# Transposes of the next block by DMA in the mixer, and part of the gated sum on GpSimd

## The edit

In the tiles past the first (m > 0), the four blocks of the next stage's input are no longer transposed by TensorE and copied by ScalarE: SyncE's queue transposes each from hbuf into hT by DMA, once VectorE has written it, and the next stage waits for all four. In all mixers GpSimd adds the attention branch's products (n = 4 to 7 and 12 to 15) to the accumulator in place of VectorE. VectorE's output gate of the first half (gated_out) is spread in another way over chunks 4 to 7, and ScalarE copies the first block's transposed probabilities before the exponentials of the second.

```diff
--- before.py
+++ after.py
@@ -115,6 +115,7 @@
     return plan, phase
 
 
+ATTENTION = (4, 5, 6, 7, 12, 13, 14, 15)
 AHEAD = ()
 NEXT_AT = (17, 18, 19, 21)
 NEXT_BANK = (0, 1, 2, 0)
@@ -303,6 +304,7 @@
         x_in = [sem(f"x_in{i}") for i in range(NX)]
         y_out = [sem(f"y_out{i}") for i in range(NX)]
         gain_in = [sem(f"gain_in{i}") for i in range(NG)]
+        turned = sem("turned")
 
         gplan = gain_plan(ntiles)
         chunks = {f: hidden_chunks(f) for f in (1, 2)}
@@ -352,6 +354,9 @@
         def y_fill(u, b):
             n = u * NB + b
             return y_out[n % NX], 16 * (n // NX + 1)
+
+        def turned_fill(stage, u):
+            return turned, 64 * (2 * (u // 2 - 1) + (1 if stage == "mix" else 2))
 
         def trailing(kv, f, i):
 
@@ -426,6 +431,13 @@
                         load_gain(gain_no(m, "pre2"))
                     if i == phase[m, "mix", 1] + 4:
                         load_gain(gain_no(m, "post2"))
+                    for h in range(2):
+                        if m and i == phase[m, "mix", h] + 20:
+                            nx = ("mix", 2 * m + 1) if h == 0 else ("ffn2", 2 * m)
+                            for b in range(NB):
+                                sp.wait_ge(dve_done, V["hb", nx[0], nx[1], b])
+                                c0 = (U if h == 0 else 0) + b * 128
+                                sp.dma_start_transpose(out=hT[:, :, c0:c0 + 128], in_=hbuf[:, b, :]).then_inc(turned, 16)
                     if i == phase[m, 2] + 4:
                         load_gain(gain_no(m, "final"))
                         if m + 1 < ntiles:
@@ -487,11 +499,22 @@
                 pool.tensor_tensor(out=mixedT[:, g, :], in0=other[:, 16:n], in1=pT_ext[:, g, 16:n],
                                    op=ALU.subtract).then_inc(pool_done, G.tick("mixed", u, g))
 
-            sums_due = {}
+            def attention_sum(u, n):
+
+                pool.wait_ge(dve_done, V["gate", u, n])
+                pool.wait_ge(dve_done, V["macc", u, n // 8, 0, n % 4])
+                acc = macc[n // 8][:, n % 4, :]
+                pool.tensor_tensor(out=acc, in0=acc, in1=sigt[:, n % 2, :], op=ALU.add).then_inc(
+                    pool_done, G.tick("attention", u, n))
+
+            sums_due, attention_due = {}, {}
             for m in range(ntiles):
                 for h in range(2):
                     sums_due[phase[m, "mix", h] + 7] = (2 * m + h, (0, 1))
                     sums_due[phase[m, "mix", h] + 8] = (2 * m + h, (2, 3))
+                    for jg in range(2):
+                        attention_due[phase[m, "mix", h] + 14 + 4 * jg] = (2 * m + h, (8 * jg + 4, 8 * jg + 5, 8 * jg + 6))
+                        attention_due[phase[m, "mix", h] + 16 + 4 * jg] = (2 * m + h, (8 * jg + 7,))
             for i, slab in enumerate(plan):
                 if i >= NSLOT:
                     pool.wait_ge(pe_done, P["slab used", i - NSLOT])
@@ -517,6 +540,10 @@
                     u, gs = sums_due[i]
                     for g in gs:
                         window_sums(u, g)
+                if i in attention_due:
+                    u, ns = attention_due[i]
+                    for n in ns:
+                        attention_sum(u, n)
 
 
         def pe_program(pe):
@@ -529,6 +556,13 @@
 
             def mm(out, lhsT, rhs, start, stop):
                 return pe.matmul(out, lhsT=lhsT, rhs=rhs, start=start, stop=stop)
+
+            def block_in(stage, u, b):
+
+                if u >= 2 and (stage, u % 2) in (("mix", 1), ("ffn2", 0)):
+                    pe.wait_ge(*turned_fill(stage, u))
+                else:
+                    pe.wait_ge(act_done, A["hT", stage, u, b])
 
             def transposes(stage, u, b, bank):
 
@@ -579,7 +613,7 @@
                     if kv and g in (3, 4):
                         n += 1
                 for b in range(NB):
-                    pe.wait_ge(act_done, A["hT", st, u0, b])
+                    block_in(st, u0, b)
                 for i, (h, g, j) in enumerate(chunks[f]):
                     jj = j - groups(f)[g][0]
                     ia, ca, ib, cb = no[g]
@@ -757,7 +791,7 @@
 
 
                 for b in range(NB):
-                    pe.wait_ge(act_done, A["hT", "mix", u, b])
+                    block_in("mix", u, b)
                 if u == 0:
                     pe.wait_ge(wpool_in, 32)
                     pe.wait_ge(dve_done, V["wfu"])
@@ -1024,7 +1058,7 @@
                     if 16 <= n < 23:
                         up_gate(n + 1)
                     up_map(n)
-                    if n in NEXT_AT:
+                    if m == 0 and n in NEXT_AT:
                         b = NEXT_AT.index(n)
                         if b < 2:
                             after("rso", u, 1, b)
@@ -1035,7 +1069,12 @@
                         tr_next(b, NEXT_BANK[b])
 
                 def free_0(b):
-                    after(*(("hT", *nx, 3), ("hT", *nx, 1), ("hT", *nx, 2), ("sig", u, 23))[b])
+                    if m == 0:
+                        after(*(("hT", *nx, 3), ("hT", *nx, 1), ("hT", *nx, 2), ("sig", u, 23))[b])
+                    elif b == 2:
+                        pe.wait_ge(dve_done, V["oT", u, 7])
+                    else:
+                        after(*(("rso", u, 1, 0), ("rso", u, 1, 1), (), ("sig", u, 23))[b])
 
                 def free_1(b):
                     if b % 2 == 0:
@@ -1308,8 +1347,8 @@
                 pooled(0, 3)
                 pooled(1, 4)
                 pooled(2, 0)
+                probs(0, 1)
                 exps(1, 6, 7)
-                probs(0, 1)
                 pooled(3, 5)
                 value(0, 0, 4)
                 value(1, 0, 3)
@@ -1369,7 +1408,9 @@
 
                 def gate_sigmoid(n):
                     act.wait_ge(pe_done, P["z", u, n])
-                    if n >= 2:
+                    if n - 2 in ATTENTION:
+                        act.wait_ge(pool_done, G["attention", u, n - 2])
+                    elif n >= 2:
                         act.wait_ge(dve_done, V["gate used", u, n - 2])
                     act.activation(out=sigt[:, n % 2, :], in_=bk[(6, 4, 3)[n % 3]][:], func=AF.Sigmoid).then_inc(
                         act_done, A.tick("sig", u, n))
@@ -1396,7 +1437,7 @@
                 rstd_x(nx, un, 0, 4, 0)
                 for n in range(11, 24):
                     gate_sigmoid(n)
-                    if n - 1 in NEXT_AT:
+                    if m == 0 and n - 1 in NEXT_AT:
                         next_hT(NEXT_AT.index(n - 1))
                 for b in range(NB):
                     square_out("mix", u, 0, b)
@@ -1680,13 +1721,9 @@
                         return
                     dve.tensor_tensor(out=sigt[:, n % 2, :], in0=sigt[:, n % 2, :], in1=by[:], op=ALU.mult).then_inc(
                         dve_done, V.tick("gate", u, n))
-                    dve.wait_ge(dve_done, V["gate", u, n])
-                    dve.wait_ge(dve_done, V["macc", u, jg, step - 1, jj])
-                    if step == 1:
-                        dve.tensor_tensor(out=acc, in0=acc, in1=sigt[:, n % 2, :], op=ALU.add).then_inc(
-                            dve_done, V.tick("gate used", u, n))
-                        V["macc", u, jg, step, jj] = V.n
-                    else:
+                    if step == 2:
+                        dve.wait_ge(dve_done, V["gate", u, n])
+                        dve.wait_ge(pool_done, G["attention", u, 8 * jg + 4 + jj])
                         dve.tensor_tensor(out=mergedT[:, jg * 4 + jj, :], in0=acc, in1=sigt[:, n % 2, :],
                                           op=ALU.add).then_inc(dve_done, V.tick("gate used", u, n))
                         V["merged", u, jg * 4 + jj] = V.n
@@ -1715,16 +1752,13 @@
                 for c in range(4, 8):
                     state(c)
                     gate(2 * c - 6)
-                    if c == 4:
-                        gated_out(0, 0)
-                    if c == 7:
-                        gated_out(0, 1)
+                    if c != 6:
+                        gated_out(0, (0, 1, 0, 2)[c - 4])
                     take_o(u, c, bk[2])
                     gate(2 * c - 5)
                 gate(10)
-                gated_out(0, 2)
+                gated_out(0, 3)
                 gate(11)
-                gated_out(0, 3)
                 for n in range(12, 24):
                     gate(n)
                     if n < 16:
```

## The program it belongs to

```python
h  = rms_norm(x, mix_pre_g)
q, k, v, g_out, f_low, p_in, xq, gates = split(h @ w_in)
y_a = (rms_norm(gla_chunked(q, k, v, log_a)) * silu(g_out)) @ w_up_gla   # recurrence over 64-frame chunks
y_b = multiscale_pool(p_in) @ w_up_pool
y_c = memory_cross_attention(xq, mem) @ w_up_xattn
gt = sigmoid(gates)
merged = gt[0] * y_a + gt[1] * y_b + gt[2] * y_c
x = x + rms_norm(merged @ w_o)
```

## Where the time went without the edit

| | before |
|---|---|
| median of 3 runs | 3248.98 us (3246.27 to 3713.15) |
| the profiled execution | 3247.74 us |
| its span, slowest core | 3246.1 us |
| spans of the eight cores | 3226.2 to 3246.1 us |
| granted TensorE clock, mean of a core | 0.995 to 0.997 |
| busy: TensorE / VectorE / ScalarE / GpSimd | 97% / 41% / 40% / 12% |
| DMA, mean | 143 GB/s |

### Its profile

One profiled execution on the slowest core, in us unless ns is written; L12 is line 12 of the kernel. 1 busy time (PEld: TensorE's weight loads), 2 busy tenths in 40 slices (PEclk: granted clock), 3 DMA queues, 4 the chain that ended last, 5 costly groups with the idle time before them and its releaser, 6 DMA issues.

```text
span 3246.1 us, 47374 instructions; the slowest of 8 cores (3226.2 to 3246.1 us)
## 1 busy us (share of the span) xinstructions
PE 3161.1 (97%) x16192; PEld 1483.8 (46%) x16192; DVE 1318.6 (41%) x1897; ACT 1284.0 (40%) x2473; POOL 383.2 (12%) x520
## 2 busy tenths in 40 slices
PE   6999999999999999999999999999999999999998
PEld 3444444444444444444444444444444444444443
DVE  3115555522421556542331246563133225656313
ACT  4115637412411565641241255653133127474313
POOL 0002112000000312100000030300000003030000
PEclk9999999999999999999999999999999999999999
DMA  9998993877533333322362333332254243434223
GB/s 201 196 249 191 213 245 98 190 168 186 184 129 115 133 130 137 130 91 104 123 205 81 130 130 136 131 127 103 76 176 155 75 146 111 163 104 149 79 88 133
DMA packets 76121, 463.63 MB, mean 143 GB/s; under 512 B 9072, under 2 KB 9328, under 8 KB 32240
## 3 DMA queue, kind: packets, MB, share of 16 engines
q0 software_dynamic: 52992, 354.84, 38.3%
q1 hardware_dynamic: 22896, 105.76, 9.3%
HBM read 446.28 MB, written 72.35 MB: 160 GB/s over the span
## 4 chain that ended last, share of the span: by engine, by line
PE 83%; DVE 5%; DMA 4%; ACT 4%; issue 4%; POOL 0%; DVEq 0%; SPq 0%; ACTq 0%; POOLq 0%
PE ps L531 81%; PE ps L537 1%; DMA wring<-w_in 1%; DMA wscr<-wring 1%; DVE state L1664 1%; DMA xres<-x 1%; ACT uT L1267 1%; DVE satmp L1681 1%; DMA wring<-w_o 1%; DMA y<-xres 0%; DVE uT L1739 0%; ACT satmp L1374 0%; DVE hbuf L1701 0%; ACT dump L1084 0%; DVE uT L1562 0%
## 5 line engine op out<-in xcount | busy, mean ns | idle before, releaser
L531 PE MATMUL ps<-hT,wring 128*128 128x512 bf16 x8704 | 1944.1, 381 | 7.1 <-DMA wring<-w_in 5.6
L531 PEld LDWEIGHTS ps<-hT,wring 128*128 128x128 bf16 x8704 | 845.0, 98 | 1018.9 <-issue 40.1
L531 PE MATMUL ps<-wring,uT 128*128 128x512 bf16 x3328 | 725.0, 380 | 2.8 <-DMA wring<-w_o 2.8
L1497 DVE TENSOR_TENSOR uT<-satmp,ps 128x512 bf16<-128x512 f32 x352 | 241.9, 688 | 911.5 <-PE ps L531 867.0
L1126 ACT ACTIVATE satmp<-ps 128x512 f32<-128x512 f32 x352 | 209.6, 597 | 848.0 <-PE ps L531 847.8
L531 PEld LDWEIGHTS ps<-wring,uT 128*128 128x128 bf16 x3328 | 325.4, 98 | 393.7 <-issue 5.6
L503 POOL DMA_DIRECT2D wring<-wscr x307 | 163.0, 531 | 2279.1 <-PE ps L531 2170.2
L1077 ACT ACTIVATE dump<-ps 128x512 bf16<-128x512 f32 x192 | 114.7, 598 | 473.1 <-PE ps L531 469.6
L1443 DVE TENSOR_TENSOR ybuf<-ps,gbuf 128x512 f32<-128x512 f32 x192 | 132.1, 691 | 402.0 <-ACT dump L1077 399.0
L1374 ACT ACTIVATE satmp<-ps 128x512 f32<-128x512 f32 x192 | 112.1, 593 | 178.3 <-PE ps L531 115.4
L1432 DVE SCALAR_TENSOR_TENSOR hbuf<-xres,rsx,gbuf 128x1024 bf16<-128x1024 f32 x96 | 119.7, 1280 | 94.4 <-ACT rsx L1105 88.0
(11 more groups left out here) (116 smaller groups left out, 1818.0 us busy)
## 6 DMA issues: line engine op xcount, KB each, us to landing
wring<-wscr POOLq DMA_DIRECT2D x245, 1024.0 KB, 5.7
wscr<-wring SPq DMA_DIRECT2D x47, 1024.0 KB, 15.2
wring<-w_in POOLq DMA_DIRECT2D x35, 1024.0 KB, 18.3
wring<-wscr POOLq DMA_DIRECT2D x28, 768.0 KB, 4.6
wring<-wscr POOLq DMA_DIRECT2D x34, 512.0 KB, 4.2
xres<-x SPq DMA_DIRECT2D x32, 512.0 KB, 8.1
y<-xres SPq DMA_DIRECT2D x32, 512.0 KB, 5.3
wring<-w_out POOLq DMA_DIRECT2D x8, 1024.0 KB, 15.5
```

The source lines that it names most:

```text
L531: return pe.matmul(out, lhsT=lhsT, rhs=rhs, start=start, stop=stop)
L1497: dve.tensor_tensor(out=uT[:, j, h * U:(h + 1) * U], in0=satmp[:, i % 2, :], in1=psb[(base + 2 * (i % 3) + 1) % 8][:], op=ALU.mult).then_i ...
```

## A guess before measuring

TensorE was taken to bound the kernel, busy 3161.1 of 3246.1 us. The terms summed as 3249 - 10.8 - 12 - 1 = 3225 us; the forecast was 3226 us, range 3206 to 3265 us.

## Measured

The kernel needs nearly the same time, 0.46% less.

| | before | after |
|---|---|---|
| median, 20 runs each | 3252.77 us | 3239.54 us |
| ratio to before, 95% interval | | 0.9954 (0.9935 to 0.9972) |
| the profiled execution | 3247.74 us | 3238.11 us |
| its span, slowest core | 3246.1 us | 3236.6 us |
| busy: TensorE / VectorE | 3161.1 / 1318.6 us | 3150.3 / 1308.9 us |

The change is worth 15 us of 3253 (interval 9 to 21): faster, by well under 2%. In some executions the cores of one die had a lower granted clock and took up to 580 us longer; ratios leave these executions out, the plain medians do not.

The account below looks back on a forecast made before the run.

Parts of the forecast that it names:

- Transposes: 10.8 us: Six of eight mixers lose four groups of eight TensorE transposes, 0.45 us each in the chain: 24 x 0.45 = 10.8 us.
- The transposing DMAs fit unseen: Before the next stage, four DMAs in a row have about 34 us, over 8 us each, so they should cost nothing.
- the rival of a DMA several times slower, 12 or 25 us each: Next stage starts late six times: about 3600 us at 25 us each, 3280 at 12; slower by over 2%: 0.14.
- Additions and output gate: 12 us: Eight VectorE additions less per mixer return most of TensorE's 2.5 us waits: some 1.5 us in all eight, 12 us.
- Probabilities copied first: 1 us: In the mixers, moving the eviction of the probabilities gives 0 to 3 us, counted as 1.

## Review

### Why the prediction was nearly right, and what it missed

3226 us was forecast, 23 us below before; measured were 3239.54 us, 15 us below by the ratio of 0.9954 to 3252.77 us. Direction and range held; the gain was about two thirds of the forecast. The range, 3206 to 3265 us, also holds no gain at all and says little of the terms, which are judged one by one here.

**The main cause.** Each of the six mixers past the first tile went from 164.4 us (two of them 164.7) to 161.4 us, 18.6 us in all. 1.8 us of each is TensorE's transposes, shown by a kernel with the DMA transposes alone (162.6 us). 1.2 us is VectorE's relief, shown by the changed kernel with all additions back on VectorE (162.6 us again) and by the one with the transposes back on TensorE (163.2 to 163.5 us). Of this some 4 us is lost in the first mixer (181.3 us on average with the additions on GpSimd, 177.0 us without), which leaves 14 us of the 15 measured.

**Transposes: 10.8 us. Right.** The step was 24 groups of eight at 0.45 us of the chain. TensorE's busy time fell by 10.8 us. With the DMA transposes alone the six mixers lost 6 x 1.8 = 10.8 us, 0.3 us more in two of them, and the median span of cores at a granted clock of 0.994 or more fell by 10.2 us.

**The transposing DMAs fit unseen. Nearly right.** The row of the page after, and the answer for that line on the slowest core:

```profile
hT<-hbuf SPq DMA_TRANSPOSE x24, 5.8
...
L440 SPq DMA_TRANSPOSE hT<-hbuf x24: 1217/1358/2488, 1220.6 to 2973.5; - x24
...
DMA to landing us min/median/max: 3.1/5.8/26.4
```

The step was that each transposing DMA has over 8 us, so that none is waited for. The median was 5.8 us, so the rival of a DMA several times slower, 12 or 25 us each, did not happen. (Its price for 12 us, 3280 us, was too low by the forecast's own figures: four in a row would be 14 us over the 34 us that they have, six times, or some 3310 us.) But one took 26.4 us. It made TensorE wait once, 4.0 us, and two more cores waited 3.6 and 5.1 us in the same mixer, which took 165 to 167 us there and not 161.4. In another execution of the same kernel two cores waited 4.6 and 4.7 us in this mixer again. The wait costs more than itself: the granted clock fell to 0.50 behind the 4.0 us, the lower of its two levels (1.2 and 2.4 GHz), and the next mixer took 162.3 us there and not 161.4. The step held for the usual case and not for the worst. The Trainium skill, Advanced Engine Details and Errata, section X-Bar Transpose (TRN2), says that transposing DMAs are as fast as regular ones. Here the trace does not agree: a block of 256 KB (128 x 1024 of two bytes) lands in 5.8 us, a plain 512 KB store of y in 5.2 us. The two differ also in that the store goes to HBM.

**Additions and output gate: 12 us. Mis-sized, and this is the step that failed.** The forecast took 1.5 us from each of eight mixers for eight additions fewer on VectorE. Six gave 1.2 us, some 7.3 us in all. The second mixer gave 0 (164.4 us before and after), and the first cost some 4 us, so the term is worth 3 us. It went wrong in three ways. First, in naming the source: TensorE's wait of 1.6 us for the output gate went away with the new order of the output gate and all additions still on VectorE. That order by itself gave nothing, as the wait for the recurrence's state rose from 0.5 to 1.8 us in its place (0.5 us with the DMA transposes alone). The additions by themselves, put into the first tile of the kernel before, took 0.8 us out of the stretch of the second mixer in which TensorE waits for the state, and left the wait for the output gate at 1.7 us. Together they gave 1.2 us. Second, the forecast costed GpSimd's addition by its duration (1.2 us; the trace shows 1.26 to 1.53 us) and not by its place: behind a weight DMA that in the first tile waits 9 to 10 us for a store. ScalarE stood 28.9 us for GpSimd in the first mixer, with one wait of 15.4 us. With the first tile's additions back on VectorE no wait for GpSimd was among its longest, and the kernel's ratio was 0.9933 (0.9898 to 0.9968). Third, a gain in one place can be lost in another: in the second mixer the stretch with the output gate's wait won 1.3 us, and an earlier stretch lost 1.2 us, most of it in a longer wait for VectorE's normed probabilities (1.2 us in place of 0.3). With the first tile's additions on VectorE that wait is 0.3 us in the second mixer too.

**Probabilities copied first: 1 us. It was 0.** TensorE's wait of 1.3 us for that copy turned into two, 0.6 us for it and 0.3 us for the normed probabilities of the next block, and matmuls 110 to 184 of a mixer, counted from its start, take 13.4 us before and after in the mixers past the first tile.

**What stays open.** The exact cost in the first mixer: 2 to 8 us, by profiles 4.3, and by the one kernel with nothing but these additions 1.6 us of span. In that stretch GpSimd waits for stores of weights even without the additions, and its length differs by up to 12 us between cores of one execution. Why VectorE is late in the second mixer: its scans start some 0.35 us later and two of them take 3.8 us and not 2.7, beside GpSimd's window sums, but only with the additions on GpSimd in the first tile. What the additions alone would give past the first tile was not run; the 0.8 us is from the second mixer.

### What to carry to other kernels

Work given to an idle engine takes its place in that engine's queue: look at what stands ahead of it in every phase of the kernel, not only at its duration and the engine's busy share. A queue that issues DMAs behind waits for stores is no place for work that others need soon, at least not in the phase in which it stores. And where two waits of some microsecond stand in neighbouring stretches, changing the order alone may only move one into the other: sum the waits of the whole stage before counting a gain. Stage lengths, counted by matmuls, repeated to 0.1 us here where the whole time varied by 10 us or more, so small parts are better told apart by them.

### What the runs showed of the hardware

- A DMA transpose from SBUF to SBUF of 128 x 1024 bf16 held SyncE's queue for 1.36 us and landed 5.8 us (median of 24) after its issue, at best 3.1 us. The queue's packets rose from 22896 to 48240, 1056 per transpose.
- Late ones come with traffic. Core 7, DMAs issued from 2005 to 2045 us (KB each, us to landing):

```profile
wring<-wscr POOLq DMA_DIRECT2D x6, 1024.0 KB, 17.7
gbuf<-ffn_post_g SPq DMA_DIRECT2D x1, 512.0 KB, 28.6
hT<-hbuf SPq DMA_TRANSPOSE x4, 10.4
```

Weight slabs that land in 6.0 us over the whole kernel took 17.7 us here, beside the transposes. Which of them slowed the other was not tested. Over five profiled executions with transposing DMAs, of eight cores each, TensorE waited for one of them on six cores, 0.9 to 5.1 us.

- After TensorE had stood 4.0 us for the late one, the granted clock fell to its lower level for some microseconds and came back. The changed kernel, slowest core:

```profile
core 7: us, PE busy (x) PEld busy (x) DVE busy (x) ACT busy (x) POOL busy (x), PEclk, DMA share, GB/s
2042.00:2044.00 2.00, 0.34 (x2) 0.22 (x3) 0.00 (x0) 0.00 (x0) 0.00 (x0) 1.00 1.04 424
2044.00:2046.00 2.00, 2.00 (x8) 0.75 (x6) 0.00 (x0) 0.00 (x0) 0.00 (x0) 0.64 0.80 322
2046.00:2048.00 2.00, 2.00 (x6) 0.74 (x5) 0.73 (x2) 1.52 (x2) 0.00 (x0) 0.50 0.70 295
```

- A scan of 128 x 520 on VectorE took 1.23 us while GpSimd computed nothing, and 2.24 us where GpSimd's two-input elementwise instructions ran beside it (second mixer of the changed kernel, on all eight cores). No run was made to separate the two.
